# First projections as seven half-size products in three passes of tokens; VectorE forms the low parts of all the weights

**Profiler page.** The page is one execution under the profiler, slowest core; times in us unless marked ns, Lnnn a source line. Parts: engine busy times, 40 slices in busy tenths (PEclk is TensorE's granted clock), DMA queues, the critical chain, the costliest instruction groups (busy, mean ns, idle before and its releaser), DMA issues. The chain is left out here.

```text
span 2659.2 us, 37875 instructions
## 1 busy us (share of the span) xinstructions
PE 2556.5 (96%) x13998; PEld 2336.8 (88%) x13998; DVE 1224.2 (46%) x2519; ACT 856.6 (32%) x2096; POOL 592.4 (22%) x611
## 2 busy tenths in 40 slices
PE   7889999999999969999999999999999999899997
PEld 6789999999987748777899999998888889788885
DVE  6732222222233333211244545343566665688884
ACT  5421111111135533111000000002566566666662
POOL 1011111211112121111122222223222122243433
PEclk9999999999999989999999999999999999999998
DMA  5233232323255645494345454646776655644441
GB/s 205 68 118 112 76 111 86 117 76 108 87 169 166 189 147 158 142 284 145 97 109 123 107 129 100 142 95 191 247 257 210 223 191 184 213 139 160 156 152 66
DMA packets 278345, 389.11 MB, mean 146 GB/s; under 512 B 78536, under 2 KB 201184, under 8 KB 276688
## 3 DMA queue, kind: packets, MB, share of 16 engines
q1 hardware_dynamic: 273072, 343.58, 42.3%
q10 hardware_dynamic: 5152, 44.01, 5.2%
HBM read 267.86 MB, written 163.68 MB: 162 GB/s over the span
## 5 line engine op out<-in xcount | busy, mean ns | idle before, releaser
L301 PE MATMUL a_pair<-a_ht_hi,a_w_hi 128*128 128x412 f32 (+1 forms) x1280 | 453.0, 354 | 34.7 <-POOL a_w_lo L249 20.7
L303 PE MATMUL a_pair<-a_ht_hi,a_w_lo 128*128 128x412 f32 (+1 forms) x1280 | 450.9, 352 | 0.0
L302 PE MATMUL a_pair<-a_ht_lo,a_w_hi 128*128 128x412 f32 (+1 forms) x1280 | 450.8, 352 | 0.0
L1233 PE MATMUL p_pair<-p_ht_hi,p_q_hi 128*128 128x416 f32 (+1 forms) x960 | 336.0, 350 | 0.5 <-DVE p_turned L1367 0.4
L1234 PE MATMUL p_pair<-p_ht_lo,p_q_hi 128*128 128x416 f32 (+1 forms) x960 | 335.7, 350 | 0.0
L1235 PE MATMUL p_pair<-p_ht_hi,p_q_lo 128*128 128x416 f32 (+1 forms) x960 | 334.4, 348 | 0.0
L301 PEld LDWEIGHTS a_pair<-a_ht_hi,a_w_hi 128*128 128x128 f32 x1280 | 243.3, 190 | 43.5 <-issue 24.3
L302 PEld LDWEIGHTS a_pair<-a_ht_lo,a_w_hi 128*128 128x128 f32 x1280 | 243.8, 190 | 1.1
L303 PEld LDWEIGHTS a_pair<-a_ht_hi,a_w_lo 128*128 128x128 f32 x1280 | 243.3, 190 | 0.7
L1426 POOL TENSOR_TENSOR p_q_out<-p_q_out,p_turned 128x416 f32<-128x416 f32 (+1 forms) x120 | 142.3, 1202 | 397.6 <-DVE p_turned L1367 327.3
L1952 PE MATMUL p_pair<-g_w_hi,g_rows_hi 128*128 128x512 f32 (+1 forms) x520 | 220.4, 424 | 4.4 <-DVE g_rows_lo L2405 4.1
(11 more groups left out here) (215 smaller groups left out, 5108.5 us busy)
## 6 DMA issues: line engine op xcount, KB each, us to landing
out_cache_kv_g_sample<-cache_kv_g ACTq DMA_DIRECT2D x72, 410.0 KB, 3.7
p_table<-rope_columns SPq DMA_DIRECT2D x60, 416.0 KB, 3.2
scratch_q_tiles<-p_q_out SPq DMA_DIRECT2D x48, 512.0 KB, 5.7
g_q_raw<-scratch_q_tiles SPq DMA_DIRECT2D x48, 512.0 KB, 4.5
scratch_partial<-g_parts SPq DMA_DIRECT2D x32, 520.0 KB, 5.6
g_parts<-scratch_partial SPq DMA_DIRECT2D x32, 520.0 KB, 5.4
a_w_raw<-a_w_in SPq DMA_DIRECT2D x32, 512.0 KB, 4.4
g_rows_hi<-scratch_ht_tiles SPq DMA_DIRECT2D x29, 512.0 KB, 5.9
```

Of the source, the lines that this page charges most:

```text
L301: nc.tensor.matmul(out, hi, ht_hi[:, k, cols], start=(k == 0), stop=False)
L302: nc.tensor.matmul(out, hi, ht_lo[:, k, cols], start=False, stop=False)
L303: last = nc.tensor.matmul(out, lo, ht_hi[:, k, cols], start=False, stop=(k == KT - 1))
L1233: nc.tensor.matmul(out, hi, ht_hi[:, k, cols], start=(k == 0), stop=False)
```

**Timings so far.**

| what | us |
|---|---|
| time, median of 3 runs | 2657.29 |
| lowest and highest run | 2652.73, 2660.18 |
| the profiled execution | 2661.31 |
| its span, first to last instruction | 2659.2 |
| TensorE busy with matmuls | 2556.5 (96%) |
| VectorE busy | 1224.2 (46%) |
| ScalarE busy | 856.6 (32%) |
| GpSimd busy | 592.4 (22%) |
| mean granted clock of TensorE, share of full speed | 0.984 |

**Reference program.**

```python
def conv_layer(x, past, g_pre, w_in, w_conv, w_out, g_post):
    T = x.shape[1]
    h = rms_norm(x, g_pre)
    b_gate, c_gate, u_in, z = jnp.split(h @ w_in, 4, axis=-1)
    u = c_gate * u_in
    up = jnp.concatenate([past.astype(u.dtype), u], axis=1)
    y = b_gate * causal_short_conv(up, w_conv, T)
    out = (y * jax.nn.silu(z)) @ w_out
    return x + rms_norm(out, g_post), up[:, -(CONV_W - 1):]
```

**Change tried.** The two factors of `h @ w_in` are cut in halves: the features summed over into two halves of 4 x 128, the tokens of a pass into two halves of 344 (342 in passes 1 and 2), and the outputs of a unit into two gates (C and H, or B and Z). The 2 x 2 x 2 block products are replaced by seven products of sums and differences of blocks, each 4 x 3 matmuls of 128 x 128 by 128 x 344 into one bank of six. Three passes over the tokens each run through all 16 units (8 tiles of features x 2 pairs of gates), so the weights are loaded, summed and split three times. GpSimd makes four sums of weight blocks for each unit, ScalarE all seven high parts, and VectorE all seven low parts, in a ring of nine buffers, five steps ahead of TensorE. ScalarE copies the first product of a unit out of PSUM, and VectorE makes the seven sums that give the four outputs. The tokens' seven sums and their high and low parts are made once for a pass; those of the next pass are written during the last unit of the one before. The loops of the stage are unrolled. Its core:

```diff
--- before.py
+++ after.py
-CONV_CHUNK = 412
+HALF = (344, 342, 342)
+START = (0, 688, 1372)
+PASSES = 3
+WIDE = 688
...
-    CHUNK = CONV_CHUNK
-    NCH = -(-TOK // CHUNK)
-    size = [min(CHUNK, TOK - c * CHUNK) for c in range(NCH)]
-    LAST = size[-1] - NS
     NF = D // P
-    JOBS = 2 * NCH
-    QUADS = 4
-    COPY_AT = TOK - CHUNK
+    UNITS = 2 * NF
+    TOTAL = PASSES * UNITS
+    KH = KT // 2
+    STEPS = 7
+    RING = 9
+    HI_AHEAD, LO_AHEAD = 6, 5
+    LAST = 2 * HALF[-1] - NS
+    BLOCK = {0: 0, 2: 2, 5: 3}
+    SUM = {1: 1, 3: 2, 4: 0, 6: 3}
+    MOVES = 6
+    BANKS = 6
+    POOL_LOW = ()
...
+        def unit(n):
+            return n // UNITS, n % UNITS // 2, n % 2
...
+            def load_w(n):
+                p, i, half = unit(n)
+                if n >= 2:
+                    wait_low(sp, STEPS * (n - 1))
+                    sp.wait_ge(s_wsum, 4 * (n - 1))
+                sp.dma_start(raw[n % 2][:], w_in[i, half]).then_inc(s_raw[n % 2], 16)
...
         def _(pool):
-            def split_w_lo(i, k):
-
-                pool.wait_ge(s_whi, 4 * i + k + 1)
-                nc.gpsimd.tensor_tensor(w_lo[k][:], w_raw[k % 2][:], w_hi[k][:].bitcast(F32),
-                                        ALU.subtract).then_inc(s_wlo, 1)
+            def weight_sum(n, k):
+                one, other = ((raw[n % 2][:, 1, :], raw[n % 2][:, 3, :]), (sums[0][:], raw[n % 2][:, 0, :]),
+                              (raw[n % 2][:, 0, :], raw[n % 2][:, 1, :]), (raw[n % 2][:, 2, :], sums[1][:]))[k]
+                if k == 0:
+                    pool.wait_ge(s_raw[n % 2], 16 * (n // 2 + 1))
+                    pool.wait_ge(s_wsum, 4 * n)
+                if n > 0:
+                    is_low(pool, n - 1, (4, 1, 3, 6)[k])
+                if k in (1, 3):
+                    pool.wait_ge(s_wsum, 4 * n + (1, 2)[k // 2])
+                nc.gpsimd.tensor_tensor(sums[k][:], one, other, ALU.add if k == 0 else ALU.subtract)\
+                  .then_inc(s_wsum, 1)
...
+            def token_sum1(p, k):
+                pool.wait_ge(s_t2, 2 * p + k + 1)
+                pool.wait_ge(s_t[4], 2 * p)
+                if p == 0:
+                    pool.wait_ge(s_total, 2)
+                nc.gpsimd.tensor_tensor(token_source(p, 4, k), two(x[:, 1], p, k, 1), token_source(p, 1, k),
+                                        ALU.subtract).then_inc(s_t1, 1)
...
+            def multiply_u(n):
+                p, i, half = unit(n)
+                pool.wait_ge(s_ev, 6 * n + 6)
+                out = u_sb[:, 2:2 + 2 * HALF[p]]
+                nc.gpsimd.tensor_tensor(out, out, c_sb[:, 0:2 * HALF[p]], ALU.mult).then_inc(s_uc, 1)
...
         def _(pe):
+            def step(n, j):
+                p, i, half = unit(n)
+                h = HALF[p]
+                e = STEPS * n + j
+                if n % UNITS == 0:
+                    pe.wait_ge(s_t[j], 2 * (p + 1))
+                is_low(pe, n, j)
+                if e >= BANKS:
+                    m, k = divmod(e - BANKS, STEPS)
+                    if k == 0:
+                        pe.wait_ge(s_s, m + 1)
+                    else:
+                        pe.wait_ge(s_ev, 6 * m + k)
+                out = bank(e)
+                hi, lo = w_hi[e % RING], w_lo[e % RING]
+                for k in range(KH):
+                    th, tl = t_hi[j][:, k, 0:h], t_lo[j][:, k, 0:h]
+                    nc.tensor.matmul(out, hi[:, k, :], th, start=k == 0, stop=False)
+                    nc.tensor.matmul(out, hi[:, k, :], tl, start=False, stop=False)
+                    last = nc.tensor.matmul(out, lo[:, k, :], th, start=False, stop=k == KH - 1)
+                last.then_inc(s_step, 1)
...
         def _(act):
+            def token_hi(p, j, k):
+                if j in (0, 2, 3, 6):
+                    kh = 0 if j in (0, 3) else 1
+                    act.wait_ge(s_scaled, 8 * p + 4 * kh + 2 * k + 2)
+                source = {1: s_t2, 3: s_t3, 4: s_t1, 5: s_t4}
+                if j in source:
+                    act.wait_ge(source[j], 2 * p + k + 1)
+                if p > 0:
+                    act.wait_ge(s_step, STEPS * (UNITS * p - 1) + j + 1)
+                nc.scalar.activation(t_hi[j][:, 2 * k:2 * k + 2, 0:HALF[p]], token_source(p, j, k),
+                                     ACT.Copy).then_inc(s_thi[j], 1)
+            def weight_hi(e):
+                if e >= STEPS * TOTAL:
+                    return
+                n, j = divmod(e, STEPS)
+                if j in BLOCK:
+                    act.wait_ge(s_raw[n % 2], 16 * (n // 2 + 1))
                 else:
+                    act.wait_ge(s_wsum, 4 * n + SUM[j] + 1)
+                if e >= RING:
+                    act.wait_ge(s_step, e - RING + 1)
+                nc.scalar.activation(flat(w_hi[e % RING]), weight_source(e), ACT.Copy).then_inc(s_whi, 1)
+            def snap(n):
+                act.wait_ge(s_step, STEPS * n + 1)
+                if n > 0:
+                    act.wait_ge(s_ev, 6 * n - 4)
+                nc.scalar.activation(s_sb[:, 0:HALF[n // UNITS]], bank(STEPS * n), ACT.Copy).then_inc(s_s, 1)
...
         def _(dve):
+            def token_lo(p, j, k):
+                dve.wait_ge(s_thi[j], 2 * p + k + 1)
+                h = HALF[p]
+                hi, lo = (t[j][:, 2 * k:2 * k + 2, 0:h] for t in (t_hi, t_lo))
+                nc.vector.tensor_tensor(lo, token_source(p, j, k), hi.bitcast(F32), ALU.subtract).then_inc(s_t[j], 1)
+            def weight_lo(e):
+                if e >= STEPS * TOTAL or e % STEPS in POOL_LOW:
+                    return
+                dve.wait_ge(s_whi, e + 1)
+                nc.vector.tensor_tensor(flat(w_lo[e % RING]), weight_source(e), flat(w_hi[e % RING]).bitcast(F32),
+                                        ALU.subtract).then_inc(s_wlo, 1)
...
+            def evacuate(n, j):
+                h = HALF[n // UNITS]
+                m = n // 2
+                s, q, r, v = s_sb[:, 0:h], q_sb[:, 0:h], r_sb[:, 0:h], v_sb[:, 0:h]
+                out = bank(STEPS * n + j)
+                dve.wait_ge(s_step, STEPS * n + j + 1)
+                if j == 1:
+                    dve.wait_ge(s_s, n + 1)
+                    if n > 0:
+                        dve.wait_ge(s_ev, 6 * n - 2)
+                    nc.vector.tensor_tensor(q, out, s, ALU.add).then_inc(s_ev, 1)
+                if j == 2:
+                    if n % 2 == 0:
+                        dve.wait_ge(s_uc, m)
+                    elif m >= 2:
+                        dve.wait_ge(s_ystore[m % 2], 16 * (m // 2))
+                    nc.vector.tensor_tensor(first_gate(n, 0), out, s, ALU.add).then_inc(s_ev, 1)
+                if j == 3:
+                    dve.wait_ge(s_ev, 6 * n + 1)
+                    nc.vector.tensor_tensor(r, out, q, ALU.add).then_inc(s_ev, 1)
+                if j == 4:
+                    if n % 2 == 0:
+                        dve.wait_ge(s_tap2, m)
+                        dve.wait_ge(s_keep, m)
+                        if n >= UNITS * (PASSES - 1):
+                            dve.wait_ge(s_lastu, m - NF * (PASSES - 1))
+                    else:
+                        dve.wait_ge(s_y, m)
+                    dve.wait_ge(s_ev, 6 * n + 3)
+                    nc.vector.tensor_tensor(second_gate(n, 1), out, r, ALU.add)
+                    nc.vector.tensor_tensor(v, out, q, ALU.add).then_inc(s_ev, 1)
+                if j == 5:
+                    nc.vector.tensor_tensor(second_gate(n, 0), out, r, ALU.add).then_inc(s_ev, 1)
+                if j == 6:
+                    dve.wait_ge(s_ev, 6 * n + 4)
+                    nc.vector.tensor_tensor(first_gate(n, 1), out, v, ALU.add).then_inc(s_ev, 1)
...
+            for n in range(TOTAL):
+                p, i, half = unit(n)
+                u = n % UNITS
+                ahead = p + 1 < PASSES
+                for j in range(STEPS):
+                    e = STEPS * n + j
+                    if j == 0 and n > 0:
+                        evacuate(n - 1, STEPS - 1)
+                    if j > 1:
+                        evacuate(n, j - 1)
+                    if n == 0 and j < 4:
+                        for k in range(2):
+                            token_lo(0, 3 + j, k)
+                    if ahead and u == UNITS - 1 and j in (1, 2, 4, 5, 6):
+                        for k in range(2):
+                            token_lo(p + 1, j - 1, k)
+                    weight_lo(e + LO_AHEAD)
+                    if n == 2:
+                        if j == 0:
...
```

More of the change, by code:

```diff
@@ L153, in conv_phases @@
         after = conv_output_programs(nc, x_prompt, x_sample, y_t, w_out, norm_post, h_rows, hn_rows, place, at,
-                                     [x[:].rearrange("p a b -> p (a b)") for x in pair], square, eps,
-                                     s_free, (JOBS * NF - 1, JOBS * NF), s_pair, JOBS * NF)
+                                     [pair[:].rearrange("p a b -> p (a b)") for pair in x2], square, eps, s_ev, 6 * (TOTAL - 1))
```

(322 more changed lines are left out.)

690 lines of the change are left out of this document (324 added, 366 removed).

**Outcome.** Slower: a run takes 2.7% more time than it did.

The kernel became slower: 2730.86 us (median of 4 runs, 2723.4 to 2731.73) against 2658.73 us for the kernel before beside it. The ratio is 1.0269, with a 95% interval of 1.0244 to 1.0294.

The account below looks back on a forecast made before the run. TensorE was taken to bound the first projections. Matmuls -88, waits on GpSimd +8, changes of pass +14, start -10 and end +6 gave -70 us, so 2587 us, 8 in 10 between 2555 and 2640.

Parts of the forecast that it names:

- TensorE's share: First projections: 4032 matmuls at an estimated 156 ns replace 3840 at 187 ns, 630 us against 718, 88 us less.
- The wait of VectorE for GpSimd: Units of the first projections: VectorE's 11.2 us fit in 13.1, with 8 us over 48 units allowed for waits.
- The strongest way to the other side: First projections: VectorE's operations lengthen by half beside busy GpSimd, 17 us a unit, 2770 us; chance of slower 0.12.
- Too many operations: The experiments' rival, first projections: VectorE simply has too many operations, 21 to 24 in a unit; no chance given.
- The start: Start of the first projections: less to prepare, 40 us lost where 50 were before, so 10 us less.
- The changes of pass and the end: First projections: 7 us at each of two changes of pass, and 6 us more at the stage's end.

**Why the prediction was wrong.**

The forecast was 2587 us, 70 us faster; the measured time was 2730.86 us, 72 us slower. The cause is that VectorE, which has to deliver the weights' low parts and empty the PSUM banks, stands still behind GpSimd. Each unit (seven products, 84 matmuls) has four weight sums on GpSimd, 1.3 us alone and 1.7 us in the crowd. A VectorE operation that reads both its operands from SBUF waits until the GpSimd instruction under way has ended. So the low part of a weight took 1.13 us in the mean and not 0.67, VectorE was busy for 599.8 of 600 us, and the unit took 16.6 us in place of 13.1. With only the weight sums cut to 8 of 512 columns, and the same operations left on VectorE, the kernel took 2601.97 us.

Step by step:

- **TensorE's share, right.** Forecast was that the pace goes with the columns, 156 ns at 343, with no floor from the weight load, for a gain of 88 us. The 4032 matmuls start 0.16 us apart wherever TensorE isn't held up. With the sums cut they came 157 ns apart between the changes of pass, and the product with `w_out` began at 711.1 us instead of 771.6.
- **The wait of VectorE for GpSimd, the step that failed.** Forecast were 11.2 us of VectorE's work in a unit of 13.1: "it fits, with little room", and 8 us in all for waits on GpSimd. The work itself was right: 0.67 us for a low part (forecast 0.7), 0.50 us for a sum out of PSUM (0.5), 0.86 us on 684 elements (0.93, where the slope of the forecast's own rows gives 0.87), and 11.1 us a unit without the standing still. The 8 us were wrong: VectorE stood still for about 285 us in the whole stage, 6 us a unit. The prediction did say that GpSimd would be busier, but left only these 8 us for it.
- **The rows it was read from could not show it.** The forecast took its prices from two operations of the kernel before. One, 0.69 us for a low part of 512 elements, reads one operand from PSUM. The other, 0.59 us for 412 elements, reads both from SBUF but starts only when GpSimd has handed it its operand. In the first projections GpSimd was busy for 87.5 of 500 us; in the changed kernel it is busy for 392 of 600. But the trace of the kernel before did show the price at its start, where a low part of the tokens took 2.30 us beside a GpSimd instruction and 0.65 us without one.
- **The strongest way to the other side, right in kind.** It said that VectorE's operations lengthen by half beside the busy GpSimd, to 17 us a unit and 2770 us. They lengthened from 531 to 816 us, to 16.6 us a unit. With the 2.30 us on record, it deserved more than the chance of 0.12 given to a slower kernel.
- **Too many operations, refuted.** With the sums cut VectorE has the same operations and the kernel takes 129 us less. Giving VectorE the four full sums as well (192 operations more, none of them left on GpSimd) made the kernel 49 us faster than the changed one, 2681.79 us. Moving two of the seven low parts from VectorE to GpSimd brought no relief, 2740.74 us, 10 us above the changed kernel and hardly clear of noise. That VectorE makes all seven low parts is thus not the mistake; that GpSimd works beside it is.
- **The start, not cheaper.** Forecast was a start 10 us cheaper than before. The first 150 us held 548 matmuls, worth 86 us at 156 ns, so 64 us were lost, against 50 before. With the sums cut from the third unit on there were 648, and 49 us lost. GpSimd was still busy for 77 of those 150 us, so what the start costs without the crowd is not shown.
- **The changes of pass and the end, about right.** 14 and 6 us were forecast. In the changed kernel VectorE is busy without a gap through both changes of pass, so their own price is hard to read there. With the sums cut it stands alone: from 260 to 300 us TensorE did 186 matmuls and from 480 to 520 us it did 210, where 40 us hold 255 at 157 ns; that is 11 and 7 us, 18 in all. Before the product with `w_out` TensorE then stood for 6.1 us, against 1.8 in the kernel before, and for 9.8 us in the changed kernel.

The version with the sums cut leaves work out and is no kernel to use. Its 2602 us are 15 us above the forecast of 2587, and its terms say why they are near: a gain of 85 us instead of 88 at 157 ns a matmul, a start 1 us cheaper instead of 10, 18 us for the changes of pass instead of 14, and about 4 for the end instead of 6. Together that is 64 us, and the product with `w_out` did begin 60.5 us earlier than in the kernel before. The missing term was the standing still. In the changed kernel TensorE's waits for low parts of weights were 100 us, and 23 us with the sums cut; that is 77 of the 126 us by which the product with `w_out` began later. How the other 49 divide is not shown; the granted clock was lower too, 0.96 against 0.99 from 100 to 700 us.

**What to carry to other kernels.**

Before work is given to VectorE, sum its operations by their operands. In this kernel those with two SBUF operands, and small SBUF copies too, paid for the GpSimd instructions that ran beside them, and those with one operand in PSUM didn't. So a duration read from an operation with a PSUM operand, or from one that starts when GpSimd has just finished, is a lower bound only; look in the same trace for the longest of a group beside its shortest. A load of 85% that is worked out from lower bounds was no margin with GpSimd busy for 65% of the time. And when VectorE is full, moving work to GpSimd can bring nothing (two low parts of seven moved: 10 us slower, hardly clear of noise), while taking work back from GpSimd can help (four sums a unit taken back: 49 us faster).

**What the runs showed of the hardware.**

A VectorE copy of 128 x 2 elements took 1240 ns in the mean beside GpSimd's work and 0.16 us when GpSimd was done: such a copy costs the rest of the neighbour's instruction. The blocking goes both ways: with the sums cut to 8 columns, those that read another sum first took 1072 ns in the mean (two of the 48 at full width), while alone such an instruction takes 0.2 us. The length of GpSimd's instructions thus sets VectorE's waits, but small GpSimd instructions aren't free either. The profile counts the standing still as busy time: VectorE showed 599.8 of 600 us, and of the 816 us in the whole stage about 285 were standing still. And weight loads of 188 ns each didn't hold matmuls of 342 columns to more than 156 ns apart.
